# Storing the expert outputs of a mixture-of-experts layer by indexed transfers that skip empty slots, with their whole memory zeroed first

**Profiler page.** How to read it: one execution, slowest core, us unless ns; L and a number is a source line. 1 busy time by engine, 2 the same in 40 slices (tenths; PEclk the granted TensorE clock), 3 DMA queues, 4 the chain that set the end, 5 groups by cost and what they waited for, 6 DMA issues and landing times.

```text
span 700.7 us, 8049 instructions
## 1 busy us (share of the span) xinstructions
PE 584.7 (83%) x2884; PEld 361.7 (52%) x2884; DVE 247.0 (35%) x580; ACT 208.4 (30%) x444; POOL 53.7 (8%) x68
## 2 busy tenths in 40 slices
PE   5999999898899999998988842899899897778740
PEld 3687888555556578787876741333333332222210
DVE  4213222666766633444632545011111111111135
ACT  6304332666565535332231320111211111111102
POOL 3210000000000000000000112100100100000036
PEclk9999999999999999999999975799999999999985
DMA  7795223101100042222299482699999999999966
GB/s 265 211 413 187 90 91 115 36 30 60 33 31 31 30 137 90 94 92 85 82 394 409 175 350 105 232 392 411 410 409 410 410 409 410 411 410 411 404 207 225
DMA packets 47317, 161.13 MB, mean 230 GB/s; under 512 B 6529, under 2 KB 7713, under 8 KB 47282
## 3 DMA queue, kind: packets, MB, share of 16 engines
q1 hardware_dynamic: 40034, 139.17, 52.3%
q0 software_dynamic: 4624, 13.11, 5.1%
q10 hardware_dynamic: 2624, 8.39, 3.0%
HBM read 149.61 MB, written 15.24 MB: 235 GB/s over the span
## 4 chain that ended last, share of the span: by engine, by line
PE 62%; DMA 18%; DVE 8%; ACT 5%; issue 4%; SPq 1%; POOL 1%; POOLq 0%; ACTq 0%; DVEq 0%
PE bank L976 46%; DMA raw<-moe_w 12%; PE wide L976 10%; DMA raw_pre<-pre_w 3%; PE wide L1081 2%; ACT w_hi L443 2%; PE bank L991 1%; DMA h_d<-h 1%; DMA xg<-h_d,ismall 1%; SPq L315 1%; ACT sc_a L511 1%; DMA y_g<-y_d,ismall 1%; PE bank L1227 1%; DVE hid L926 1%; DVE hid L928 1%
## 5 line engine op out<-in xcount | busy, mean ns | idle before, releaser
L976 PE MATMUL bank<-raw,xT 128*64 128x512 f32 x512 | 119.6, 609 | 19.3 <-DMA raw<-moe_w 18.0
L644 DVE TENSOR_TENSOR w_lo<-raw_pre,w_hi 128x1024 fp32r<-128x1024 f32 x48 | 58.6, 1225 | 157.9 <-ACT w_hi L443 157.9
L976 PE MATMUL bank<-w_hi,hT_hi 128*128 128x512 f32 x224 | 94.5, 422 | 2.5 <-issue 2.5
L443 ACT ACTIVATE w_hi<-raw_pre 128x1024 fp32r<-128x1024 f32 x50 | 52.7, 1058 | 127.1 <-PE bank L976 91.9
L976 PE MATMUL bank<-w_lo,hT_hi 128*128 128x512 f32 x224 | 88.2, 394 | 0.0
L976 PE MATMUL bank<-w_hi,hT_lo 128*128 128x512 f32 x224 | 88.1, 393 | 0.0
L976 PEld LDWEIGHTS bank<-raw,xT 128*64 128x64 f32 x512 | 35.9, 139 | 100.1 <-issue 65.3
L976 PE MATMUL wide<-raw,hidT 128*64 128x512 f32 x256 | 60.2, 613 | 8.3 <-DVE hidT L933 8.3
L926 DVE TENSOR_TENSOR hid<-bank,sg 128x256 f32<-128x256 f32 x16 | 6.8, 424 | 140.1 <-ACT sg L593 140.1
L976 PEld LDWEIGHTS bank<-w_hi,hT_hi 128*128 128x128 f32 x224 | 42.4, 189 | 21.5 <-issue 13.5
L976 PEld LDWEIGHTS bank<-w_hi,hT_lo 128*128 128x128 f32 x224 | 42.5, 190 | 9.1
(11 more groups left out here) (198 smaller groups left out, 769.2 us busy)
## 6 DMA issues: line engine op xcount, KB each, us to landing
raw<-moe_w SPq DMA_DIRECT2D x192, 512.0 KB, 15.4
raw_pre<-pre_w SPq DMA_DIRECT2D x50, 512.0 KB, 3.3
y_d<-y_sb ACTq DMA_DIRECT2D x32, 192.0 KB, 5.8
y_d<-zeros POOLq DMA_DIRECT2D x1, 4608.0 KB, 26.9
x<-x_in SPq DMA_DIRECT2D x4, 512.0 KB, 5.9
biasB<-diag_d SPq DMA_DIRECT2D x1, 2048.0 KB, 26.9
x<-x_in SPq DMA_DIRECT2D x1, 2048.0 KB, 14.4
h_d<-h ACTq DMA_DIRECT2D x4, 512.0 KB, 5.4
```

The source lines that it names most:

```text
L443: act.activation(w_hi[s][:, :], raw_pre[s][:, :], ACT.Copy).then_inc(hi_done, 1)
L644: dve.tensor_tensor(w_lo[s][:, :], raw_pre[s][:, :], w_hi[s][:, :].bitcast(f32), ALU.subtract).then_inc(lo_done, 1)
L976: return pe.matmul(dst, lhsT, rhs, start=first, stop=last)
```

**Timings so far.**

| | before |
|---|---|
| time, median of 3 | 699.07 us (697.92 to 699.56) |
| the profiled execution's own time | 702.53 us |
| span of its trace | 700.7 us |
| TensorE (PE) busy | 584.7 us, 83% |
| VectorE (DVE) busy | 247.0 us, 35% |
| ScalarE (ACT) busy | 208.4 us, 30% |
| GpSimd (POOL) busy | 53.7 us, 8% |
| moved by transfers | 161.13 MB, mean 230 GB/s |
| granted TensorE clock, mean | 0.951 |

**Reference program.**

```python
def hier_moe(h, w_rg, b_rg, w_re, b_re, w_g, w_u, w_d):
    """Top-1 group then top-2 experts within the group; experts are SwiGLU MLPs."""
    ...
    out = jnp.zeros_like(t)
    for gi in range(N_GROUPS):          # 4 groups of 8 experts
        hg = jax.nn.silu(jnp.einsum('nd,edf->nef', t, w_g[gi])) * jnp.einsum('nd,edf->nef', t, w_u[gi])
        hg = hg * combine[:, gi, :, None].astype(hg.dtype)
        out = out + jnp.einsum('nef,efd->nd', hg, w_d[gi])
    return out.reshape(b, s, d)
```

**Change tried.** The whole of `y_d` is zeroed at the start instead of its overflow chunks alone. The two stores of a pair, which ScalarE issued, become one indirect transfer that GpSimd issues; its row indices `sidx` are made by four GpSimd operations at the start and two VectorE operations in the routing, and lie out of bounds for a slot without a token, whose row is then not written. In GpSimd's order of work the store of pair p - 3 stands ahead of the gather of pair p, and the last three stores ahead of the first gathers from `y_d`.

```diff
@@ helper of all engines
         def stored(eng, b, pairs):
             if pairs > 0:
-                eng.wait_ge(y_st[b], 32 * pairs)
+                eng.wait_ge(y_st[b], 16 * pairs)
@@ GpSimd, at the start
             row, pos = cst[:, C_ROW:C_ROW + NE], cst[:, C_POS:C_POS + NE]
+            half_row = ms[:, 11:12]
+            link(pool.tensor_scalar(half_row, cst[:, C_PCOL:C_PCOL + 1], float(SL), float(CH - SL), ALU.is_ge, ALU.mult))
+            link(pool.tensor_tensor(half_row, half_row, cst[:, C_PCOL:C_PCOL + 1], ALU.add))
+            link(pool.tensor_scalar(slot_row, row[:, 0:NP], float(2 * CH), None, ALU.mult))
+            link(pool.tensor_tensor(slot_row, slot_row, half_row.broadcast_to([P, NP]), ALU.add))
...
             pool.wait_ge(hi_done, 4)
-            pool.dma_start(y_d[NE * CH:NCH * CH].rearrange("(a p) n -> p a n", p=P),
-                           zeros[:, :].unsqueeze(1).broadcast_to([P, OVF * CH // P, D])).then_inc(zero_st, 16)
+            pool.dma_start(y_d.rearrange("(a p) n -> p a n", p=P),
+                           zeros[:, :].unsqueeze(1).broadcast_to([P, NCH * CH // P, D])).then_inc(zero_st, 16)
@@ GpSimd, expert stage
+            def outputs_st(p):
+                pool.wait_ge(y_act, p + 1)
+                pool.wait_ge(y_dve, p + 1)
+                pool.indirect_dma_start(out=y_d[0:NE * CH], out_offset=bass.IndirectOffsetOnAxis(ap=sidx[:, p:p + 1], axis=0),
+                                        in_=y_sb[:, p % 2, :], in_offset=None,
+                                        bounds_check=NE * CH - 1, oob_is_err=False).then_inc(y_st[p % 2], 16)
+
             pool.wait_ge(xg_zero, 1)
             for p in range(NP):
+                if p == 3:
+                    pool.wait_ge(sidx_ok, 1)
+                    pool.wait_ge(zero_st, 16)
                 if p >= 2:
                     pool.wait_ge(xt_ps, p - 1)
+                if p >= 3:
+                    outputs_st(p - 3)
                 pool.indirect_dma_start(out=xg[:, p % 2, :], ...)
+
+            for p in range(NP - 3, NP):
+                outputs_st(p)
@@ ScalarE, y_out(p)
                 act.activation(y_sb[:, p % 2, 0:512], bank[6], ACT.Copy).then_inc(y_act, 1)
-                act.wait_ge(y_act, p + 1)
-                act.wait_ge(y_dve, p + 1)
-                for g in range(2):
-                    act.dma_start(y_d[(2 * p + g) * CH:(2 * p + g + 1) * CH], y_sb[64 * g:64 * g + CH, p % 2, :]).then_inc(y_st[p % 2], 16)
@@ VectorE, routing
+            dve.wait_ge(map_ok, 1)
+            link(dve.tensor_scalar(sidx, gidx, float(S), float(1 << 20), ALU.is_ge, ALU.mult))
+            dve.tensor_tensor(sidx, sidx, slot_row, ALU.add).then_inc(sidx_ok, 1)
```

More of the change, by code:

```diff
@@ L143, in build @@
         gidx_ov = ismall[0:SL, 76:77]
+        sidx = ismall[:, 77:77 + NP]
+        slot_row = cst[:, C_POS + NE:C_POS + NE + NP]
         x_in_s = [sem(f"x_in{i}") for i in range(NT)]
@@ L157, in build @@
         pe_steps, qkv_ev = sem("pe_steps"), sem("qkv_ev")
-        masked, sink_ok, pos_ok = sem("masked"), sem("sink_ok"), sem("pos_ok")
+        masked, sink_ok, pos_ok, sidx_ok = sem("masked"), sem("sink_ok"), sem("pos_ok"), sem("sidx_ok")
         s_ps, s_ok, p_ok, es_ok, pn_ok, pt_ps, pt_ok, o_ps, o_hi, o_lo = [
```

**Effect.** The edit cost 1.5% of the run time.

| | before | changed |
|---|---|---|
| median (range), same chip | 699.32 us (697.92 to 700.91) | 709.96 us (709.65 to 710.57) |
| ratio to before, 95% interval | 1 | 1.0153 (1.0129 to 1.0176) |
| span of the profiled execution | 700.7 us | 707.6 us |
| moved by transfers | 161.13 MB | 165.32 MB |

The changed kernel is 10.6 us slower (interval 9.0 to 12.3). The profiled execution of before had a time of its own 3.2 us above the median of before (702.53 against 699.32), that of the changed kernel one within 0.4 us of its median (709.65), so the two traces show 6.9 us of difference and not 10.6. Where that one execution lost its 3.2 us was not located.

What follows compares the result with a forecast made beforehand. Each touched stretch had another limit: full transfers delaying weights at the start, transfers in the expert stage, GpSimd's issue order at the end. +3.4 + 0.3 - 3.8 + 2.6 = +2.5 us gave 701.6 us, range 697.5 to 708 us.

Steps and rivals of the forecast that it cites:

- Step 1: Start: the fill grows from 24 chunks to 56, by 6.3 MB, delaying a weight piece; TensorE stalls 3.4 us more.
- Step 2: Expert stage, 455 to 665 us: 512 rows, 2.1 MB or 5.1 us, fewer stored; 3.8 us saved.
- The estimated 1 us for skipped slots' entries: Expert stage: 1 us lost on skipped slots' entries, against 4.8 us of saving before the last pair.
- Step 3: Routing: two more VectorE operations cost 0.3 us.
- Step 4: End: GpSimd issues the last store, then four first gathers, so the second gathers start at 682.7 us, 2.6 us later.
- The way in which the forecast allowed a faster kernel: Fill yields to weights, no first stall, whole 5.1 us off expert stage: 697 us; faster by over 0.2% given 0.2.

**Why the prediction was wrong.**

The prediction forecast +2.5 us (701.6 us) in a range up to 708; the kernel took 709.96 us against 699.32. The direction was right, the size was not.

**The main cause.** The change pays in two places and gains almost nothing where it was meant to. The larger fill costs 4 to 5 us at the start: the old kernel with the large fill alone was slower by 5.3 us (interval 2.9 to 7.6), the changed kernel with the fill issued after the bias tables was faster by 4.9 us by ratio and 3.7 by medians, and in the changed kernel's trace the experts' input was stored 4.5 us late. The order of GpSimd's work costs about 4 us at the end: with the last store behind the first gathers the end was shorter by 4.0 us of the 4.8 that it had grown. And the 2.1 MB less to store shortened the expert stage by nothing, 217.0 us before and after, since the transfer engines with the most rows set its pace: the same number of rows, spread evenly, took 212.3 us.

**Step 1, the fill: +3.4 us. Stall right, the clock behind it missed.** The step reckoned from the shared rate that a weight piece would land 3.4 us later and TensorE would stall as much. The piece took 22.56 us instead of 18.96, 3.6 us more, and TensorE's wait grew from 0.5 to 4.1 us. What was missing is what follows the stall: from 60 to 65 us the granted clock was 0.66 of 2.4 GHz after about 4 us in which TensorE did nothing, and 14 multiplies ran in the place of 24. At 24 in 5 us the ten missing ones are 2 us. The other traces with the large fill at 25 us stalled too, for 1.8 to 4.5 us. Stalls of 1.8 and 2.6 us were followed by 5 us at 0.72 and 0.66, and one of 3.0 us by no lower clock, so that part of the price isn't the same in every execution. All in all the term measured 4 to 5 us; the intervals of the single runs are wide, and the one of the old kernel with the large fill also holds 3.4. The Trainium skill's page "DMA: Bandwidth & Descriptors", section "Queues, rings and completion order", says that each transfer engine takes turns between the queues that have work for it; the trace agrees in kind: the bias table beside the fill took 25.0 us and without it 14.9 us.

**Step 2, the expert stage: -3.8 us. This step failed.** It divided the bytes saved by the total rate of 410 GB/s. The stage is bound by transfers, as said (408 GB/s, TensorE waiting for weights 13.6 us in all, 18.0 before), but it is bound by the fullest of 16 transfer engines, not by their sum. Its end shows it: from 662.5 us on the engines fell idle one after another, while the last weight piece landed only at 667.7 us. The same 1024 stored rows took 212.3 us when they were spread over the engines, 217.0 us as the occupied slots lie, and 221.2 us when they lay in half of the partition groups, and traces of kernels with the same pattern of rows differ by about 1 us. With the reference's inputs 17 to 47 tokens go to an expert, and they fill the low slots, so the occupied rows lie unevenly over the partitions. By the Trainium skill's page "DMA: Bandwidth & Descriptors", section "The descriptor swizzle", in a transfer to 128 partitions an engine serves partitions 4k to 4k+3 and 32+4k to 35+4k of a half (k from 0 to 7). If the indirect stores are divided in the same way, the occupied slots come, over all pairs, to 98 rows on the fullest engine and 28 on the emptiest, 64 on average; the old stores of 48 rows would be 96 on each if they were spread evenly. An estimate from that rule of the Trainium skill and the rate of one engine (4 KB in 0.16 us, 410 GB/s over 16) gives 34 rows or 5.4 us for the even spread and 30 rows or 4.8 us the other way; measured were 4.7 and 4.2. The two patterns rule out a division by the partition's remainder of 16, by which the fast one would have been the crowded one. A division by blocks of eight neighbouring partitions falls too: every expert has at least 17 tokens, so one engine would have 128 rows in the changed kernel as in the crowded one, and these differ by 4.2 us. This doesn't prove the rule in every detail.

The estimated 1 us for skipped slots' entries is in line with the trace, though not measured alone: GpSimd's queue has 3840 packets more than before (8464 against 4624), of which 1536 are zeros' rows and 1024 stored rows; the 1280 left would be one packet for each of the 1024 skipped slots and 16 for each of the 16 stores. The rate from 500 to 550 us fell from 410 to 408 GB/s, which over 210 us is 1 us.

**Step 3, two more VectorE operations: +0.3 us.** They cost nothing that the trace shows: in the changed kernel they run at 436.1 and 436.3 us, behind the operation that releases the first gather, which is on the chain. What did change there was not forecast: that gather landed in 4.4 us instead of 6.4, and in 4.4 to 5.0 us in all six traces with the new stores against 6.4 and 6.5 us in the two with the old ones. This gave back about 2 us; why is open.

**Step 4, the end: +2.6 us. Cause right, price too low.** It counted only the issue: the second gathers started 8.1 us after the start of the last output copy instead of 4.8, 3.3 us later. But the first gathers feed VectorE's four first sums, 4.87 us of work that used to run while the last store landed and the second gathers began (677.71 to 682.58 us). Now the first of them waited until 684.71 us and the third until 689.36 us, so the second outputs' sums began late as well. The end grew by 4.8 us, of which 4.0 came back when the last store was put behind the first gathers; the remaining 0.8 us is with the indirect store, whose transfer took 3.48 us in place of 2.70 after an issue 1.5 us behind the copy's start.

**The sum.** 3.4 + 0.3 - 3.8 + 2.6 was forecast. The traces of before and changed give 4.4 us to the first gather, -2.3 from there to the first output copy, 0 in the expert stage and 4.8 at the end, 6.9 in all; a second trace of the changed kernel, set against the same trace of before, gives 5.9. By the runs' times the loss was 10.6 us (9.0 to 12.3) in the first measurement and 8.2 us (6.2 to 10.2) in a second. The traced execution of before took 3.2 us more than its median in the first measurement, and where it lost them is not known; that is most of what the trace is short of 10.6 us. The way in which the forecast allowed a faster kernel, a fill that yields to the weights and 5.1 us off the expert stage, failed in both halves.

**What to carry to other kernels.**

When transfers limit a stage, count the bytes of each transfer engine, not their sum: skipping rows helps only if rows are skipped on the fullest engine, and slots filled from the bottom crowd a few engines. Zeroing that has no hurry belongs in a stretch where no needed load queues beside it; the same 11 MB cost 4 to 5 us or nothing that the trace shows, by when they were issued. And before an instruction is put into the in-order stream of an engine near the end, see what the instructions behind it feed: a delayed gather costs its issue and also the work that used to hide behind the store.

**What the runs showed of the hardware.**

- An indirect store that writes 64 of 128 rows had three different prices by which rows they were: a stage of 212.3, 217.0 and 221.2 us with the same bytes.
- A mean busy share of 1.03 can hide uneven engines: it read 1.03 from 500 to 650 us in the changed kernel and in the evenly spread one, though their stages differ by 4.7 us. There the last 8 us, in which the share falls in steps, show it. With the rows on half of the engines the same window read 1.02, at 398 GB/s against 408 and 409.
- A stall of about 4 us, in full-speed work of TensorE, was followed by 5 us at a mean granted clock of 0.66. Stalls of 2.6 and 1.8 us were followed by 0.66 and 0.72, and one of 3.0 us by full clock, so the length of the stall alone did not decide it.
- The first gather of the expert stage landed in 4.4 to 5.0 us in six kernels whose outputs are stored by GpSimd, and in 6.4 and 6.5 us in two where ScalarE stores them, although no output had been stored yet.
